# The first three weight blocks of the input projections, loaded and split during the first norm on POOL

**Profiler page.** The page is one execution under the profiler, slowest core; times in us unless marked ns, Lnnn a source line. Parts: engine busy times, 40 slices in busy tenths (PEclk is TensorE's granted clock), DMA queues, the critical chain, the costliest instruction groups (busy, mean ns, idle before and its releaser), DMA issues. The chain is left out here.

```text
span 4569.0 us, 62694 instructions
## 1 busy us (share of the span) xinstructions
PE 4185.0 (92%) x24128; PEld 3625.7 (79%) x24128; DVE 2202.3 (48%) x3170; ACT 1395.1 (31%) x2256; POOL 1155.4 (25%) x647
## 2 busy tenths in 40 slices
PE   7999796999999899769999999879997999999998
PEld 6888665888888888657888888767886778888887
DVE  5643354555555555664333333456664333333334
ACT  4321463333333333232111111234544321111112
POOL 1120234333333333132111111203332221111112
PEclk8999878999999999889999999979999999999999
DMA  4222583111111110231111111210002211111112
GB/s 117 83 87 87 172 296 107 47 47 47 47 47 47 47 47 19 90 127 43 45 37 37 37 37 43 95 29 10 10 1 83 74 42 46 37 37 37 37 37 101
DMA packets 205274, 287.16 MB, mean 63 GB/s; under 512 B 31184, under 2 KB 148240, under 8 KB 205088
## 3 DMA queue, kind: packets, MB, share of 16 engines
q1 hardware_dynamic: 205088, 284.45, 18.7%
HBM read 206.42 MB, written 77.99 MB: 62 GB/s over the span
## 5 line engine op out<-in xcount | busy, mean ns | idle before, releaser
L817 DVE TENSOR_TENSOR top_acc<-top_acc,ffn_down 128x512 f32<-128x512 f32 x600 | 412.3, 687 | 358.5 <-PE ffn_down L110 357.8
L108 PE MATMUL ffn_up<-hT_ffn_high,ffn_w_high 128*128 128x512 f32 (+1 forms) x1536 | 544.5, 354 | 4.9 <-DVE hT_ffn_low L779 4.9
L110 PE MATMUL ffn_up<-hT_ffn_high,ffn_w_low 128*128 128x512 f32 (+1 forms) x1536 | 544.1, 354 | 0.0
L109 PE MATMUL ffn_up<-hT_ffn_low,ffn_w_high 128*128 128x512 f32 (+1 forms) x1536 | 543.9, 354 | 0.0
L108 PE MATMUL ffn_down<-ffn_w_high,ffn_f_high 128*128 128x512 f32 x1280 | 498.7, 390 | 0.0
L109 PE MATMUL ffn_down<-ffn_w_low,ffn_f_high 128*128 128x512 f32 x1280 | 498.5, 389 | 0.0
L110 PE MATMUL ffn_down<-ffn_w_high,ffn_f_low 128*128 128x512 f32 x1280 | 498.1, 389 | 0.0
L806 DVE TENSOR_TENSOR ffn_square<-ffn_relu 128x512 f32<-128x512 f32 (+1 forms) x192 | 146.7, 764 | 641.1 <-ACT ffn_relu L732 641.1
L762 POOL TENSOR_TENSOR ffn_w_low<-up_w_raw,ffn_w_high 128x2048 fp32r<-128x2048 f32 x32 | 147.5, 4610 | 737.1 <-ACT ffn_w_high L738 721.5
L108 PEld LDWEIGHTS ffn_up<-hT_ffn_high,ffn_w_high 128*128 128x128 f32 x1536 | 290.7, 189 | 46.4 <-issue 5.5
L109 PEld LDWEIGHTS ffn_up<-hT_ffn_low,ffn_w_high 128*128 128x128 f32 x1536 | 290.7, 189 | 41.0
(11 more groups left out here) (448 smaller groups left out, 9039.9 us busy)
## 6 DMA issues: line engine op xcount, KB each, us to landing
up_w_raw<-in_w_ff SPq DMA_DIRECT2D x64, 1024.0 KB, 5.2
s_tm_both<-prepare_tb SPq DMA_DIRECT2D x20, 512.0 KB, 7.5
s_fm_dir<-prepare_fd SPq DMA_DIRECT2D x20, 512.0 KB, 6.3
scan_tb<-s_tm_both SPq DMA_DIRECT2D x20, 512.0 KB, 3.6
scan_fb<-s_fm_both SPq DMA_DIRECT2D x20, 512.0 KB, 4.3
scan_fd<-s_fm_dir SPq DMA_DIRECT2D x20, 512.0 KB, 4.8
up_w_raw<-s_x SPq DMA_DIRECT2D x20, 512.0 KB, 4.7
top_acc<-in_w_in_even SPq DMA_DIRECT2D x18, 512.0 KB, 5.2
```

The costliest lines, as they stand in the source:

```text
L108: pe.matmul(out, stationary[0], moving[0], start=start, stop=False)
L109: pe.matmul(out, stationary[0], moving[1], start=False, stop=False)
L110: return pe.matmul(out, stationary[1], moving[0], start=False, stop=stop)
L817: dve.tensor_tensor(a, a, out_of(u), ALU.add).then_inc(added, 1)
```

**Old kernel.**

| what | value |
|---|---|
| median of 3 runs | 4567.61 us (4558.76 to 4569.26) |
| the profiled execution: its own time / its span | 4570.8 us / 4569.0 us |
| PE busy in the span | 4185.0 us (92%) |
| DVE busy | 2202.3 us (48%) |
| ACT busy | 1395.1 us (31%) |
| POOL busy | 1155.4 us (25%) |
| mean granted TensorE clock | 0.943 |
| matmuls of the input projections, three groups of 648 | 231.5, 231.0 and 230.7 us |

**Task.**

```python
def rms_norm(x, g, eps=EPS):
    xf = x.astype(jnp.float32)
    y = xf * lax.rsqrt(jnp.mean(xf * xf, -1, keepdims=True) + eps)
    return (y * g.astype(jnp.float32)).astype(x.dtype)

def encoder_trunk(x, p):
    for layer in range(DEPTH):
        i = layer // 2
        h = rms_norm(x, p['norm_mix_pre'][layer])
        if layer % 2 == 0:
            cols = h @ p['w_in_even'][i]
            a_out = gdn_mixer(cols[..., :GDN_COLS], ...)   # its first 3*512 columns go through a 5-tap convolution
            b_out = rwkv7_mixer(cols[..., GDN_COLS:], ...) # these go through a 3-tap token shift
            mix = jnp.concatenate([a_out, b_out], -1) @ p['w_out_even'][i]
        else:
            ...
        x = x + rms_norm(mix, p['norm_mix_post'][layer])
        h = rms_norm(x, p['norm_ffn_pre'][layer])
        f = jnp.square(jax.nn.relu(h @ p['w_ff1'][layer])) @ p['w_ff2'][layer]
        x = x + rms_norm(f, p['norm_ffn_post'][layer])
    return x
```

**Modification.** The raw buffers, the split weights and their semaphores become an object made before the norm. In the norm, SyncE loads block 2 right after the first token tile into a buffer of its own, and blocks 0 and 1, once two tiles are normalized, into the rows of `top_acc` that held these two. POOL makes the high and the low part of all three there, the high part with a copy that ScalarE did before. The projection stage then has neither the three loads nor the first split; ScalarE gives the first credits before it waits for VectorE's zeroing. Other buffers in `top_acc` move to make place.

```diff
--- before.py
+++ after.py
@@ -115,7 +115,7 @@
     return tuple(part[index] for part in pair)
 
 
-def residual_norm(nc, E, x_src, x_dst, hT, ident, gain_rows, X, g_post, g_pre, up=None):
+def residual_norm(nc, E, x_src, x_dst, hT, ident, gain_rows, X, g_post, g_pre, up=None, columns=None):
 
 
 
@@ -167,6 +167,8 @@
             if mixed:
                 for t in range(1, AHEAD):
                     load(t)
+            if columns is not None:
+                sp.dma_start(columns.w_raw[2], columns.wv[:, :, 2 * P:3 * P]).then_inc(columns.w_loaded[2], 16)
             if up is not None:
                 sp.dma_start(up.w1_raw[:, :, :], up.w1v[:, :, 0:up.n]).then_inc(up.w1_loaded, 16)
                 sp.dma_start(up.w2_raw[:, :, :], up.w2v[:, 0:up.n // P, :]).then_inc(up.w2_loaded, 16)
@@ -193,6 +195,10 @@
                     if t >= AHEAD and x_src is not None:
                         sp.wait_ge(loaded[t % AHEAD], 16 * (t // AHEAD))
                     load(t)
+            if columns is not None:
+                sp.wait_ge(h_ready, 2)
+                for j in range(2):
+                    sp.dma_start(columns.w_raw[j], columns.wv[:, :, j * P:(j + 1) * P]).then_inc(columns.w_loaded[j], 16)
 
         @block.scalar
         def _(act):
@@ -230,6 +236,14 @@
                     pool.wait_ge(loaded[t % AHEAD], 16 * (t // AHEAD) + 16)
                     pool.wait_ge(mix_scaled, t + 1)
                     pool.tensor_tensor(x_new(t), X[:, t, :], x_old[t % AHEAD][:, :], ALU.add).then_inc(x_updated, 1)
+            if columns is not None:
+                for n, j in enumerate((2, 0, 1)):
+                    high, low = columns.w[j]
+                    pool.wait_ge(columns.w_loaded[j], 16)
+                    pool.tensor_copy(high[:, :, :], columns.w_raw[j]).then_inc(columns.w_high, 1)
+                    pool.wait_ge(columns.w_high, n + 1)
+                    pool.tensor_tensor(low[:, :, :], columns.w_raw[j], high[:, :, :].bitcast(F32), ALU.subtract).then_inc(columns.w_low, 1)
+                pool.wait_ge(columns.w_low, 3)
 
         @block.vector
         def _(dve):
@@ -296,34 +310,45 @@
             ap = flat[0:n, at:at + size]
             return ap.rearrange("p (a b) -> p a b", a=shape[0]) if len(shape) == 2 else ap
 
-        self.padded = [rows(j * PADDED, PADDED) for j in range(3)]
-        at = 3 * PADDED
+        self.w_raw = [rows(j * KB * P, KB, P) for j in range(2)]
+        base = 2 * KB * P
+        self.padded = [rows(base + j * PADDED, PADDED) for j in range(3)]
+        at = base + 3 * PADDED
         self.mixed = [rows(at + j * SPAN, SPAN) for j in range(3)]
-        at += 3 * SPAN
-        self.w_raw = [rows(at + j * KB * P, KB, P) for j in range(2)]
-        assert at + 2 * KB * P <= TILES * D
-        self.w2, self.a2, self.g2 = (rows(j * RW, RW) for j in range(3))
-        self.w0 = rows(3 * RW, 2 * RW)
-        self.ones = rows(5 * RW, P)
-        self.incl = [rows(5 * RW + (1 + d) * P, P) for d in range(2)]
-        self.excl = [rows(5 * RW + (3 + d) * P, P) for d in range(2)]
-        self.norm_cols = rows(5 * RW + 5 * P, 3 * GH, NORMS)
-        small = 5 * RW + 5 * P + 3 * GH * NORMS
+        assert at + 3 * SPAN <= TILES * D
+        self.w2, self.a2, self.g2 = (rows(base + j * RW, RW) for j in range(3))
+        self.w0 = rows(base + 3 * RW, 2 * RW)
+        more = base + 5 * RW
+        self.ones = rows(more, P)
+        self.incl = [rows(more + (1 + d) * P, P) for d in range(2)]
+        self.excl = [rows(more + (3 + d) * P, P) for d in range(2)]
+        self.norm_cols = rows(more + 5 * P, 3 * GH, NORMS)
+        small = more + 5 * P + 3 * GH * NORMS
         self.head_cols = rows(small, 2)
         self.a_log, self.dt = (rows(small + 2 + j * 2 * GH, 2 * GH) for j in range(2))
         small += 2 + 4 * GH
         self.a0 = [rows(small + d * RB, RB) for d in range(2)]
         self.k_k, self.k_a, self.r_k = (rows(small + (2 + j) * RB, RB) for j in range(3))
-        assert small + 5 * RB <= 3 * PADDED
-        at = 3 * PADDED
-        self.norm_rows = rows(at, 3 * GH, P, n=NORMS)
-        self.rk = rows(at + 3 * GH * P, RWKV_BLOCKS, P)
-        self.qkv = rows(at + (3 * GH + RWKV_BLOCKS) * P, CONV_BLOCKS, P)
+        assert small + 5 * RB <= at
+        self.norm_rows = rows(0, 3 * GH, P, n=NORMS)
+        self.rk = rows(at, RWKV_BLOCKS, P)
+        self.qkv = rows(at + RWKV_BLOCKS * P, CONV_BLOCKS, P)
+        self.spare = (rows(3 * GH * P, RW), rows(at + (RWKV_BLOCKS + CONV_BLOCKS) * P, RW))
         self.params, self.rate_params = E.sem("params"), E.sem("rate_params")
         self.rk_loaded, self.qkv_loaded = E.sem("rk_loaded"), E.sem("qkv_loaded")
 
 
-def in_projections(nc, E, hT, w_in, gates, conv_w, mu, o_norm_w, conv_dst, shift_dst, z_dst, ins, after):
+class FirstColumns:
+
+    def __init__(self, E, w_in, raw):
+        self.wv = w_in.rearrange("(k p) n -> p k n", p=P)
+        self.w_raw = raw + [E.sb("w_raw2", [P, KB, P])[:, :, :]]
+        self.w = [E.pair(f"w{j}", [P, KB, P]) for j in range(3)]
+        self.w_loaded = [E.sem(f"w_loaded{j}") for j in range(3)]
+        self.w_high, self.w_low = E.sem("w_high"), E.sem("w_low")
+
+
+def in_projections(nc, E, hT, columns, gates, conv_w, mu, o_norm_w, conv_dst, shift_dst, z_dst, ins, after):
 
     CONV, SHIFT = CONV_BLOCKS // 3, RWKV_BLOCKS // 3
     TURNS = CONV + SHIFT
@@ -331,8 +356,9 @@
     n_ab = 4 * GH
     H = (GW + n_ab) // 2
     REST = GW - H
-    w_raw = after.w_raw + [E.sb("w_raw2", [P, KB, P])[:, :, :]]
-    w = [E.pair(f"w{j}", [P, KB, P]) for j in range(3)]
+    w_raw, w, wv = columns.w_raw, columns.w, columns.wv
+    w_loaded, w_high, w_low = columns.w_loaded, columns.w_high, columns.w_low
+    E.made += w_loaded + [w_high, w_low]
     padded, mixed = after.padded, after.mixed
     conv_tap = E.sb("conv_tap", [P, CONV_BLOCKS, TAPS])
     shift_tap = E.sb("shift_tap", [P, RWKV_BLOCKS, 3])
@@ -343,15 +369,13 @@
     z = [E.sb(f"z{j}", [P, GW]) for j in range(2)]
     bank = E.banks(8)
     BANK = (0, 1, 2, 3, 4, 5, 6, 7, 2)
-    w_loaded = [E.sem(f"w_loaded{j}") for j in range(3)]
     stored = [E.sem(f"stored{j}") for j in range(3)]
     z_stored = [E.sem(f"z_stored{j}") for j in range(2)]
-    w_high, w_low, multiplied, copied, taps_done, silu_done, conv_chain, shift_chain, zeroed, taps_loaded, setup_chain = (
-        E.sem(n) for n in ("w_high", "w_low", "multiplied", "copied", "taps_done", "silu_done", "conv_chain", "shift_chain",
+    multiplied, copied, taps_done, silu_done, conv_chain, shift_chain, zeroed, taps_loaded, setup_chain = (
+        E.sem(n) for n in ("multiplied", "copied", "taps_done", "silu_done", "conv_chain", "shift_chain",
                            "zeroed", "taps_loaded", "setup_chain"))
     z_loaded, o_norm_loaded, z_w_high, z_w_low, z_product, z_silu, z_done, ab_done = (
         E.sem(n) for n in ("z_loaded", "o_norm_loaded", "z_w_high", "z_w_low", "z_product", "z_silu", "z_done", "ab_done"))
-    wv = w_in.rearrange("(k p) n -> p k n", p=P)
     CREDIT = 3
 
     with nc.Block() as block:
@@ -373,8 +397,6 @@
                 sp.wait_ge(taps_done, 3 * i + (3 * CONV + j + 1 + CREDIT))
                 store(i, CONV + i, j, shift_dst)
 
-            for j in range(3):
-                load(j, slice(j * P, (j + 1) * P))
             for u in range(TAPS):
                 sp.dma_start(conv_tap[:, :, u], conv_w[u].rearrange("(b p) -> p b", p=P),
                              allow_slow_non_contiguous=True).then_inc(taps_loaded, 16)
@@ -469,8 +491,8 @@
                     pool.tensor_tensor(w[j][1][:, :, :], w_raw[j], w[j][0][:, :, :].bitcast(F32),
                                        ALU.subtract).then_inc(w_low, 1)
 
-            with pool.Fori(0, CONV + 1) as i:
-                low(i)
+            with pool.Fori(0, CONV) as i:
+                low(i + 1)
             for k in range(KB):
                 pool.wait_ge(z_w_high, k + 1)
                 pool.tensor_tensor(z_low[:, k, :], z_raw[:, k, :], z_high[:, k, :].bitcast(F32), ALU.subtract).then_inc(z_w_low, 1)
@@ -501,10 +523,8 @@
                 if conv:
                     silu(i, 2)
 
-            for j in range(3):
-                high(0, j)
+            act.sem_inc(copied, CREDIT)
             act.wait_ge(zeroed, 3)
-            act.sem_inc(copied, CREDIT)
             with act.Fori(0, CONV) as i:
                 turn(i, True, True)
             act.wait_ge(z_loaded, 16)
@@ -3232,9 +3252,11 @@
         first = FirstTokens(top, acc)
         with ExitStack() as wide:
             hT = pair(wide, "hT_first")
-            phase("norm0", residual_norm, x_in, None, hT, ident, gain_rows, acc, None, gain("norm_mix_pre", 0))
-            w_in = ins["w_in_even"][0]
-            phase("project", in_projections, hT, w_in, gates, ins["gdn_conv"][0], ins["rwkv_mu"][0], ins["gdn_o_norm"][0],
+            _, ahead = scope("columns")
+            ahead.stack = ahead.sems = wide
```

(3 more changed lines are left out.)

**Outcome.** New time over old: 0.9979, so close to no change.

| | kernel before | changed kernel |
|---|---|---|
| median | 4569.05 us (4558.76 to 4580.33, 16 runs) | 4559.98 us (4551.6 to 4566.95, 16 runs) |
| ratio, 95% interval | 1 | 0.9979 (0.9970 to 0.9987) |
| profiled execution: its time / span | 4570.8 / 4569.0 us | 4554.0 / 4552.2 us |
| mean granted TensorE clock there | 0.943 | 0.946 |

The changed kernel is 0.21% faster, 9.6 us by the ratio (5.9 to 13.7), a small gain clear of the noise.

What follows compares the result with a forecast made beforehand. The prediction took TensorE's wait for the weight chain between norm and projections as the bound there, with TensorE busy afterwards to 100 us. Terms: -7.1 + 0.3 = -6.8 us, giving 4561 us, range 4554 to 4568.

Steps and rivals of the forecast that it cites:

- The start: First projection matmul, at the norm's end: starts at about 46.6 us instead of 53.7, 7.1 us gained.
- What lets it start then: Gap before the first projection matmul: wait put down to POOL's subtraction; without it TensorE is free at stage opening, about 46.6 us.
- The clock: TensorE around the first projection matmul: same ramp, 0.50 for 4.7 us after it, then 1.00, only earlier; nothing won or lost.
- The added work in the norm: POOL in the norm: six instructions, 14.3 us, hidden; late loads there by about 26 us, done near 36, before 44.4.
- The cost to the rows: Start of the norm: third load ahead of the token rows may delay the first rows; 0.3 us booked.
- The slower rival: In the norm, POOL's 14.3 us and the early load hold back VectorE and rows; about 4575 us; slower given 0.05.
- The sum: Whole kernel: -7.1 us for the earlier start plus 0.3 us for the rows, -6.8 us, 0.15%.

**Why the prediction was right in size and mostly right in its steps.**

The main cause: in the kernel before, the first projection matmul needed two things that came late. POOL's subtraction of the first weight block, behind its load and copy, ended at 53.57 us, and ScalarE gave the first credits (its word to TensorE that a PSUM bank may be written) at 53.3, once its copy of the third block had begun. The change took both out of the gap between the norm and the projections: the matmul started at 46.75 us instead of 53.71, 6.96 us earlier. Neither of the two is enough alone. With the same buffer places and the early credit, but the split back in the projection stage, the kernel took 4571.05 us beside 4568.0 of the kernel before: no gain. With the split in the norm, but the credit behind the zeroing of VectorE's buffers, the matmul started at 50.61 us and the kernel took 4565.85 us. With block 0 alone split in the norm and the early credit it took 4558.75 us, a ratio of 0.9975 to the kernel before, beside 0.9979 of the whole change: all of the gain.

The time itself, 4561 us forecast and 4559.98 measured, agrees better than its parts, and that is luck: the forecast started from the median of three runs, 4567.61 us, where sixteen gave 4569.05, and its gain was 2.8 us below the measured one; the two partly cancel.

- The start. Forecast was 7.1 us, from the first matmul at 53.7 to the opening of the stage at 46.6; measured 6.96. This term was right.
- What lets it start then. The prediction put the wait down to POOL's subtraction alone and said that TensorE is free when its stage opens. It passed over a second condition, the first credits, which came only 0.3 us ahead of the subtraction. With the credit put behind the zeroing the first matmul started at 50.61 us, and the ratio to the kernel before was 0.9992 (0.9983 to 1.0001). So 3.86 of the 6.96 us hang on two exchanged lines. The term above came out right because the change has these lines, not because the prediction had reasoned about them.
- The clock. Forecast was the same ramp, only earlier. The stretch at the granted clock of 0.50 behind the first matmul was 5.35 us instead of 4.7. At half speed these 0.65 us give about 0.3 us less work, and the lead of the matched instructions indeed was 6.6 or 6.7 us behind the ramp, from 6.96 us at the first matmul. This isn't the change's doing: in a second execution of the unchanged kernel the stretch was 5.3 us. The Trainium skill (TensorE: Matmul & The Clock Gate, section "What's actually happening") says that the number of slow matmuls at a start differs from run to run of one kernel; the two executions of the unchanged kernel, with 4.7 and 5.3 us, agree.
- The added work in the norm. Forecast was that it hides, with 14.3 us as an upper bound for six POOL instructions, done near 36 us. It took 10.2 us, three times 1.04 + 2.36, and ended at 33.88 us, 10.7 us before the norm did. One small step missed: the late loads were to be there by 26 us and were used at 26.98, since the load ahead of the token rows pushed the last rows' issue from 16.13 to 18.37 us and the weights' own to 20.02. In four traces without that load the last rows went out at 15.9 to 16.2 us, and with block 0 alone loaded in the norm it was used at 24.80. The slack swallowed the delay. With thirty more subtractions in the norm (72.6 us of POOL work) the first matmul came 62.3 us later: some 10 us were slack, everything beyond it counted.
- The cost to the rows. Booked were 0.3 us, an estimate without a row. No such cost shows: the norm's last instruction came 0.2 us later, and in the second trace of the unchanged kernel the norm ran 0.2 us later too, from its first tiles on.
- The slower rival, that POOL holds back VectorE in the norm. VectorE's two large instructions per tile took 1.28 and 1.22 us in 27 to 34 us, while POOL was busy, and 1.28 and 1.22 us in the kernel before, where POOL was idle. The Trainium skill (SBUF — State Buffer, section "Who interferes with whom") says that a VectorE instruction with at most one input in SBUF, outside the two-port modes, does not contend with POOL. Each of these has one tile-sized input in SBUF and one in PSUM, and the trace agrees.
- The sum. Forecast 6.8 us, measured 9.6 (5.9 to 13.7). The interval holds the forecast. The unchanged kernel, traced twice, had the first matmul at 53.71 and 53.88 us although its norm ended 0.7 us earlier the second time: the gap from the norm's end to the first matmul was 9.3 and 10.1 us, and the first load took 3.94 and 4.78 us. So the one trace that the forecast used showed the shorter gap; by the other the gain would be 0.8 us more. Up to the end of the projections the changed kernel's trace led the second of these by 7.2 us, and the first by 8.3, 1.7 of them from a stretch of lower clock there. The rest up to 9.6, some 2 us, was not settled: the two profiles of the same unchanged kernel ended 11.4 us apart, more than there is to find.

**What to carry to other kernels.**

When a stage boundary leaves the busiest engine idle, list every condition of its first instruction: stage open, operands ready, credits given; taking away the last one only gains up to the next. Here the profile's row named the subtraction, and the credits, only 0.3 us ahead of it, were the next. Only what the first instruction needs has to be ready ahead: one block of three was enough, once the credits no longer stood behind the copies of the others. A single trace can't price changes of 0.2% at the end of the program; read them where they act, and let many runs give the total.

**What was not expected of the hardware.**

POOL's copy of 128x1024 elements took 1.04 us where its subtraction of the same size took 2.36, and ScalarE's copy, which it replaced, 1.06. The Trainium skill (GPSIMD Engine Reference, section "2.1 Instruction dispatch") says that POOL's two inputs share one read port of SBUF, so that a two-input body pays at least about 2.5 cycles an element. The rows show no cycles, but that two inputs took 2.3 times as long as one is in line with it.

The same kind of load at the start of the projection stage, 512 KB each and issued as the first of three, was usable after 3.94 us (46.15 to 50.09) and 4.78 us (45.48 to 50.26) in two executions of the kernel before, and after 5.38 us with the split in the projection stage and the buffers in their new places. The gap from the norm's end to the first matmul grew by the same amounts: 9.3, 10.1 and 10.7 us. A load on the way to the first instruction adds this spread to its start; one behind 10 us of slack doesn't (in the norm block 0 was used at 24.80 us in one kernel and 26.98 in another, and the first matmul started at 46.66 and 46.75).
